# A fused hybrid decoder layer on eight cores: two query tiles and a gate tile loaded by quarters, shift tiles moved

**Trace summary.** One profiled execution on the slowest core, in us unless ns is written; L12 is line 12 of the kernel. 1 busy time (PEld: TensorE's weight loads), 2 busy tenths in 40 slices (PEclk: granted clock), 3 DMA queues, 4 the chain that ended last, 5 costly groups with the idle time before them and its releaser, 6 DMA issues.

```text
span 578.1 us, 9092 instructions; the slowest of 8 cores (568.3 to 578.1 us)
## 1 busy us (share of the span) xinstructions
PE 508.4 (88%) x2954; PEld 238.8 (41%) x2954; DVE 275.8 (48%) x521; ACT 190.6 (33%) x539; POOL 127.7 (22%) x142
## 2 busy tenths in 40 slices
PE   0335869998999997999999999999999999999992
PEld 0232433443444465444444344444444444444441
DVE  1333311455200025336455556567767756855553
ACT  0655422210000015045562433445455354122221
POOL 5111300100000003000100221220001534577772
PEclk9999779999999999699999999999999999999997
DMA  8999999999999929999996289099970970553313
GB/s 219 209 251 264 162 156 158 154 157 159 158 156 156 154 30 143 199 156 156 163 157 99 23 124 145 9 147 170 156 106 8 220 211 2 218 219 147 146 74 145
DMA packets 61568, 85.05 MB, mean 147 GB/s; under 512 B 1274, under 2 KB 57682, under 8 KB 58196
## 3 DMA queue, kind: packets, MB, share of 16 engines
q0 software_dynamic: 55728, 55.58, 69.9%
q1 hardware_dynamic: 4612, 28.33, 13.7%
q10 hardware_dynamic: 1184, 0.57, 0.6%
HBM read 131.66 MB, written 8.39 MB: 242 GB/s over the span
## 4 chain that ended last, share of the span: by engine, by line
PE 61%; DMA 17%; DVE 9%; issue 6%; ACT 3%; POOL 2%; DVEq 1%; ACTq 0%; POOLq 0%; SPq 0%
PE pp L849 59%; DMA ring<-w_ada 8%; DMA aT<-x 4%; DMA ring<-w_in 3%; DMA hTa<-ln_g 2%; ACT sb_P L547 2%; DVE tnha L598 2%; PE pp L971 1%; DVE pp L722 1%; DVE sb_nmax L730 1%; POOL hTa L444 1%; POOL aT L418 1%; DVE hTa L598 1%; DVE sb_lnst L795 1%; DVE aT L595 1%
## 5 line engine op out<-in xcount | busy, mean ns | idle before, releaser
L849 PE MATMUL pp<-hTa,ring 128*128 128x512 bf16 x768 | 180.7, 392 | 9.3 <-DMA ring<-w_in 4.2
L849 PEld LDWEIGHTS pp<-hTa,ring 128*128 128x128 bf16 x768 | 75.3, 100 | 107.5 <-issue 34.3
L849 PE MATMUL pp<-ring,aT 128*128 128x512 bf16 x512 | 113.3, 379 | 1.8 <-DVE mrow L598 1.3
L849 PEld LDWEIGHTS pp<-ring,aT 128*128 128x128 bf16 x512 | 49.1, 98 | 60.6 <-issue 4.2
L538 ACT ACTIVATE sb_P<-sb_P,sb_rden 128x128 bf16<-128x128 bf16 x128 | 40.9, 390 | 91.9 <-DVE sb_rden L737 91.9
L849 PE MATMUL pp<-ring,hTa 128*128 128x512 bf16 x256 | 57.6, 379 | 0.0
L547 ACT ACTIVATE sb_P<-pp,sb_nmax 128x129 bf16<-128x129 f32 x128 | 45.5, 370 | 29.8 <-DVE sb_nmax L730 29.8
L444 POOL TENSOR_TENSOR hTa<-hTa 128x512 f32<-128x512 f32 x31 | 50.9, 1662 | 13.3 <-DMA hTa<-x 9.1
L583 ACT ACTIVATE cacta<-hTa 128x512 bf16<-128x512 f32 x32 | 20.2, 631 | 65.1 <-POOL hTa L444 62.7
L896 PE MATMUL pp<-sb_ident,aT 128*128 128x128 bf16 x144 | 15.4, 294 | 26.9 <-DVE aT L595 25.4
L849 PEld LDWEIGHTS pp<-ring,hTa 128*128 128x128 bf16 x256 | 24.2, 98 | 31.6 <-issue 4.5
(11 more groups left out here) (136 smaller groups left out, 529.9 us busy)
## 6 DMA issues: line engine op xcount, KB each, us to landing
ring<-w_ada POOLq DMA_DIRECT2D x9, 2048.0 KB, 34.8
ring<-w_in POOLq DMA_DIRECT2D x8, 2048.0 KB, 48.1
aT<-x SPq DMA_DIRECT2D x9, 1024.0 KB, 11.6
ring<-w_out POOLq DMA_DIRECT2D x4, 2048.0 KB, 24.0
hTa<-x SPq DMA_DIRECT2D x8, 1024.0 KB, 5.3
y<-hTa SPq DMA_DIRECT2D x7, 1024.0 KB, 4.1
vn<-w_ada POOLq DMA_DIRECT2D x3, 2048.0 KB, 47.1
aT<-w_in POOLq DMA_DIRECT2D x1, 2048.0 KB, 66.3
```

The lines of the kernel that those rows point to most:

```text
L849: return e.matmul(out, lhsT=lhs, rhs=rhs, start=start, stop=stop)
```

**Timings so far.**

| | before |
|---|---|
| median of 3 runs | 581.12 us |
| lowest to highest | 577.86 to 582.68 us |
| the profiled execution | 579.67 us |
| its span on the slowest core (core 1) | 578.1 us |
| spans of the eight cores | 568.3 to 578.1 us |
| PE busy | 508.4 us, 88% |
| DVE busy | 275.8 us, 48% |
| ACT busy | 190.6 us, 33% |
| moved by DMA | 85.05 MB, mean 147 GB/s |
| chain that ended last | PE 61%, DMA 17%, DVE 9%, issue 6% |

**Reference program.**

```python
mod = silu(c) @ w_ada + b_ada                        # 2048 x 6144
shift, scale, gate = split(mod, 3)
h = rms_norm(x, norm_g) * (1.0 + scale) + shift
z = h @ w_in                                         # 2048 x 5376
q, k, v, g_attn, u, v_s, g_sgu = split(z)
attn = sliding_window_sink_attention(q, k, v, sinks) * silu(g_attn)
sgu = chunked_spatial_gating(u, v_s, ...) * silu(g_sgu)
x = x + gate * (concat(attn, sgu) @ w_out)
return rms_norm(x, final_g)
```

**Patch.** Tiles `q0`, `q1` and `ga0` are each loaded by four transfers of four chunks, each with a semaphore of its own. The quarters of `q0` and `q1` are issued between the scale tiles: `sc0`, first quarters, `sc1`, second quarters, and so on. The query parts then run chunk group by chunk group, eight parts for each `j`, with the row and the columns of the next scale tile between two such groups of parts on TensorE, and the scaling at the same place on VectorE and ScalarE. `u1` is issued ahead of `sh0`; the rows of `sh0` and `sh1` move from behind groups 9 and 12 to behind 12 and 14. The row of `sh3` and its columns move later in `V1`. `GA0` waits for its tile by quarters.

```diff
--- before.py
+++ after.py
@@ -30,7 +30,7 @@
 
 SHM, COM, GTM = 4, 5, 6
 
-SHIFT_AT = {9: 4, 12: 5, 16: 6}
+SHIFT_AT = {12: 4, 14: 5, 16: 6}
 GATE_AT = {23: 0, 28: 1, 30: 2, 33: 3}
 
 OUTS = [(b, h) for h in range(2) for b in range(3)] + [(b, h) for b in range(3, 8) for h in range(2)]
@@ -40,8 +40,7 @@
 
 
 
-PARTS = [(j, g) for j in range(2) for g in (0, 2, 1, 3)] + [(j, g) for j in range(2) for g in range(4, 8)]
-PARTS += [(2, g) for g in (0, 2, 1, 3, 4, 5, 6, 7)] + [(3, g) for g in (2, 3, 0, 4, 5, 1, 6, 7)]
+PARTS = [(j, g) for j in range(3) for g in (0, 2, 1, 3, 4, 5, 6, 7)] + [(3, g) for g in (2, 3, 0, 4, 5, 1, 6, 7)]
 SUMS = [(j, g) for j, g in PARTS if g >= 2]
 
 
@@ -240,23 +239,27 @@
     pool_mix, pool_ml, pool_a, pool_ft, pool_fr = sem("pool_mix"), sem("pool_mixlast"), sem("pool_resid"), sem("pool_ftmp"), sem("pool_frstd")
 
 
+
     def wcol(dram, c0, n=512):
         return dram[:, c0:c0 + n].rearrange("(k p) n -> p k n", p=128)
 
     XD = ((act_sq, 9), (dve_xn, 9))
     tiles = [("sc0", 1, ()), ("q0", 0, ()), ("sc1", 3, ()), ("q1", 2, ()),
              ("sc2", 1, ((pe_ada, 1),)), ("sc3", 5, ((act_sq, 9), (pe_su, 4))), ("u0", 4, XD),
-             ("sh0", 1, ((pe_ada, 3),)), ("u1", 3, ((pe_ada, 2),)), ("sh1", 5, ((pe_ada, 4),)),
+             ("u1", 3, ((pe_ada, 2),)), ("sh0", 1, ((pe_ada, 3),)), ("sh1", 5, ((pe_ada, 4),)),
              ("kv", 6, ((dve_sp, 36),)), ("sh2", 1, ((pe_ada, 5),)), ("sh3", 5, ((pe_ada, 6),)),
              ("ga0", 1, ((pe_ada, 7),)), ("ga1", 5, ((pe_ada, 8),)), ("g0", 0, ((pe_ada, 9),)),
              ("vs0", 3, ((pe_ada, 12),)), ("vs1", 2, ((pe_ada, 10),)), ("g1", 1, ((pe_g, done(GA0 + 3)),)),
              ("g2", 0, ((pe_ada, 14),)), ("gs0", 1, ((pe_ada, 15),)), ("g3", 0, ((pe_ada, 16),)),
              ("gs1", 0, ((pe_ada, 17),)), ("w0", 3, ((pe_g, done(GS0 - 1)),)), ("w1", 2, ((pe_g, done(GS0 - 1)),)),
              ("w2", 1, ((pe_g, done(GS0 + 3)),)), ("w3", 0, ((pe_g, done(OUT0 - 1)),))]
+    QUARTERED = ("q0", "q1", "ga0")
+    d_quarter = {name: [sem("d_%s_%d" % (name, j)) for j in range(4)] for name in QUARTERED}
     tile_at = {}
     uses = [0] * 7
     for name, slot, free in tiles:
-        uses[slot] += 1
+        if name not in QUARTERED:
+            uses[slot] += 1
         tile_at[name] = (slot, 16 * uses[slot], free)
     src_of = {}
     for j in range(4):
@@ -348,12 +351,23 @@
                     e.wait_ge(s, v)
                 e.dma_start(out=ring[slot], in_=src_of[name]).then_inc(d_ring[slot], 16)
 
+            def load_quarter(name, j):
+                slot, _, free = tile_at[name]
+                for s, v in free:
+                    e.wait_ge(s, v)
+                e.dma_start(out=ring[slot][:, 4 * j:4 * j + 4],
+                            in_=src_of[name][:, 4 * j:4 * j + 4]).then_inc(d_quarter[name][j], 16)
+
             e.memset(identf, 1.0).then_inc(pool_su, 1)
             e.wait_ge(pool_su, 1)
             e.affine_select(out=identf, in_=identf, pattern=[[-1, 128]], compare_op=ALU.is_equal, fill=0.0,
                             base=0, channel_multiplier=1).then_inc(pool_su, 1)
-            for name in ("sc0", "q0", "sc1", "q1"):
-                load(name)
+            load("sc0")
+            for j in range(2):
+                if j == 1:
+                    load("sc1")
+                load_quarter("q0", j)
+                load_quarter("q1", j)
             e.memset(onec, 1.0)
             e.memset(mhalf, -0.5).then_inc(pool_su, 1)
             e.memset(ssq, 0.0).then_inc(pool_su, 1)
@@ -388,7 +402,15 @@
                 o = gate_bc[:, sl(t, 512)]
                 e.tensor_tensor(out=o, in0=o, in1=modrow[:, t % 2], op=ALU.add).then_inc(pool_gt, 1)
 
-            for name in ("sc2", "sc3", "u0", "sh0", "u1", "sh1", "kv", "sh2", "sh3", "ga0", "ga1", "g0", "vs0", "vs1", "g1"):
+            for j in range(2, 4):
+                load("sc%d" % j)
+                load_quarter("q0", j)
+                load_quarter("q1", j)
+            for name in ("u0", "u1", "sh0", "sh1", "kv", "sh2", "sh3"):
+                load(name)
+            for j in range(4):
+                load_quarter("ga0", j)
+            for name in ("ga1", "g0", "vs0", "vs1", "g1"):
                 load(name)
             gate(0)
             load("g2")
@@ -503,13 +525,9 @@
             scale(0)
             e.wait_ge(pe_su, 4)
             copy(R.rearrange("p a b -> p (a b)"), pair(2), 0.5).then_inc(act_su, 1)
-            first_part(2)
-            first_part(3)
-            mod_row(1, SC0 + 2, bank(6))
-            scale(1)
-            for g in range(4, 8):
+            for g in range(2, 8):
                 first_part(g)
-            for j in range(2, 4):
+            for j in range(1, 4):
                 mod_row(j, SC0 + j + 1, bank(6))
                 scale(j)
             e.wait_ge(pe_g, done(0))
@@ -656,12 +674,10 @@
                         ALU.add).then_inc(dve_sp, 1)
 
             scale(0)
-            scale(1)
             for j in range(1, 4):
+                scale(j)
                 for g in range(2, 8):
                     add_part(j, g)
-                    if j < 3 and g == 6:
-                        scale(j + 1)
                 if j == 3:
                     e.wait_ge(pe_g, done(1))
                     ts(qT[:, 1], pair(1), 0.125, None, ALU.mult, ALU.bypass).then_inc(dve_q, 1)
@@ -850,7 +866,8 @@
 
             def tile(name):
                 slot, count, _ = tile_at[name]
-                e.wait_ge(d_ring[slot], count)
+                if name not in QUARTERED:
+                    e.wait_ge(d_ring[slot], count)
                 return ring[slot]
 
             e.wait_ge(pool_su, 2)
@@ -917,6 +934,7 @@
 
             def part_of(j, g):
                 w = tile("q%d" % (g // 4))
+                e.wait_ge(d_quarter["q%d" % (g // 4)][j], 16)
                 n = SUMS.index((j, g)) if g >= 2 else 0
                 for h in range(2):
                     b = 4 + h if g >= 2 else 2 * g + h
@@ -936,13 +954,12 @@
             for i, (j, g) in enumerate(PARTS):
                 if i == 1:
                     e.wait_ge(act_su, 3)
-                if i == 4:
+                if i == 8:
                     scale_row(1)
                     scale_cols(1)
-                if g == 6 and 1 <= j < 3:
-                    scale_row(j + 1)
-                if g == 7 and 1 <= j < 3:
-                    scale_cols(j + 1)
+                if i in (16, 24):
+                    scale_row(i // 8)
+                    scale_cols(i // 8)
                 part_of(j, g)
 
             def scores(i):
@@ -1034,6 +1051,8 @@
                 begin(g)
                 for kc in range(16):
                     if g == GA0:
+                        if kc % 4 == 0:
+                            e.wait_ge(d_quarter[name][kc // 4], 16)
                         shifted(e, kc)
                     for h in range(2):
                         m = mm(bank(2 * pr(g) + h), w[:, kc, sl(j)], hT[:, kc, 128 + h * 512:640 + h * 512],
@@ -1073,12 +1092,11 @@
             begin(V1)
             for b in range(4, 8):
                 m = vblock(b, bank(2 * pr(V1), 128 * (b - 4), 128 * (b - 3)))
-                if b == 4:
+                if b == 6:
                     row("sh3", cact, 6, 3, False)
-                if b == 6:
-                    e.wait_ge(dve_mod, 8)
-                    cols(SHM, 0, 4).then_inc(pe_mt, 1)
             m.then_inc(pe_g, 1)
+            e.wait_ge(dve_mod, 8)
+            cols(SHM, 0, 4).then_inc(pe_mt, 1)
             e.wait_ge(dve_mod, 10)
             e.wait_ge(dve_sp, 36)
             row("q0", shc, 4, 1, True, False)
```

**After the run.** New time over old: 0.9932, so faster.

| | before | after |
|---|---|---|
| median | 579.67 us (10 runs) | 576.04 us (10 runs) |
| ratio after to before | | 0.9932, 95% interval 0.9909 to 0.9955 |
| the profiled execution | 579.67 us | 575.57 us |
| spans of the eight cores in it | 568.3 to 578.1 us, mean 574.2 | 566.3 to 573.8 us, mean 569.9 |

The change makes the kernel 0.7% faster. (In one of the ten runs after, the cores of one die ran at a lower clock, and it took 661.92 us; such runs are left out of all ratios here.)

The account below looks back on a forecast made before the run. TensorE was taken as the bound, held up by late tiles and scaling from 67 to 146 us. Gains of 3 - 1 + 3 = 5 us plus 1 us for the clock dip gave 581.1 - 6 = 575 us, range 569 to 582.

Parts of the forecast that it names:

- The gate wait goes: Ahead of GA0: the tile's first quarter lands long before its last, so the 3.17 us wait goes; counted as 3 us.
- the lost clock dip: Behind the GA0 wait: with shorter idle the dip in clock may go too, counted as 1 us.
- The u groups begin 3 us sooner: End of the query stage: parts take 77.5 us instead of 79.2 and start earlier, so u groups begin about 3 us sooner.
- forecast near 94: Scale tile loads: the tile that landed at 107.4 behind four tiles now has three ahead and lands near 94 us.
- The start of the parts: Start of the query parts: first quarters are there before the first scaling, so the start moves 1 us earlier.
- that sum: Query parts: 256 matmuls 56 us, small gaps 3, low clock 4, boundaries 14.4, given as 77.5 us.
- The strongest counter-case: Query part boundaries: two more 12 us clock dips cost about 5 us each, about 587 us; slower by over 1%: 0.09.
- Moving the row of the fourth shift tile costs 1 us: In V1: moving the sh3 row costs about 1 us, subtracted from the gain.
- The GA0 tile, issued 3 us sooner: GA0 tile load: everything up to GA0 shifts 3 us, so the tile is issued 3 us sooner and needs 18.76 us.
- The gain lasts to the end: Behind GA0: loads of later tiles have room and TensorE bounds the rest, so the 6 us gain lasts.

**Why the prediction was right in direction and off in size.**

The forecast was 575 us, 6 us less than 581.1; the kernel took 576.04 against 579.67, a ratio of 0.9932 (0.9909 to 0.9955), which is worth 3.9 us. That the time came out within 1 us of the forecast is in part luck: the kernel before took 1.45 us less over ten runs than over the three from which the forecast started. The gain stayed under 1%, to which the forecast gave 0.41, against 0.50 for more. The main cause of the gain is the gate tile loaded by quarters. Before, TensorE waited for the whole tile ahead of the first gate group (GA0), 2.5 us in the mean of eight cores, and on some ran at the lower clock behind the wait. Loading that tile by quarters and changing nothing else gave a ratio of 0.9884 (0.9835 to 0.9934); the changed kernel with the gate tile whole had 1.0078 (1.0048 to 1.0108). The main cause that it is not more: the three borders between the groups of query parts, where row, columns and scaling of the next scale tile now stand exposed (one of them stood exposed before too). With them hidden between the parts the changed kernel had 0.9707 (0.9666 to 0.9748).

**The gate wait goes (3 us forecast): right.** It was 3.17 us on the core that was read, 2.5 in the mean of the cores, and 0 after. The forecast's 1 us for the lost clock dip was right too, in the mean of the cores: from GA0 to the first scores it takes 12.8 us, against 13.8. On core 1, the slowest before, it was 12.9 against 17.8. The Trainium skill, "DMA: Bandwidth & Descriptors", section "Why a DMA increments its semaphore by 16 and not by 1", says that only the full count means that all data has landed and that an intermediate value doesn't tell which bytes have. No run here waited for a partial count. What the traces show is the use of a semaphore for each quarter: in the changed kernel with the tile whole TensorE stood up to 10.0 us ahead of GA0, with four quarters it stood on no core.

**The u groups begin 3 us sooner, because the query parts take 77.5 us: this step failed.** They began 0.5 us later (146.9 against 146.4 in the mean). The tiles came as forecast: the third scale tile landed at 93.9 us on core 1 (forecast near 94), and no part waits for a tile. The start of the parts was underrated, 2.5 us sooner instead of 1. But the parts take 82.0 us, not 77.5 (the forecast's terms add up to 77.4). On core 1 the terms of that sum are: 256 matmuls 56 us, as forecast; three borders 4.37, 4.43 and 4.43 us, together 13.2 instead of 14.4; small gaps 4.2 instead of 3, as what is left of the 82.0; and work at the lower clock 8.6 us instead of 4. That last one is the term that was mis-sized: 64 matmuls in 16.59 us, 32 in 8.51, 32 in 9.72 and 12 in 4.33, where 0.218 us each would be 13.95, 6.98, 6.98 and 2.62. Only the first two lie where the clock was low before too.

**The strongest counter-case, that the borders drop the clock: its mechanism was real.** The forecast kept it out of the sum and put it at 587 us, though 581.1 and two dips of 5 us less the 5 us gained make 586. In the stretch from 105 to 120 us all eight cores had a granted clock of 1.00 before; after, six had 0.77 to 0.81. Exposing two borders in the kernel before cost 4.2 us of idle time and 4.6 us of slower work, 1.5% of the time. The size of the case was overrated: behind the second and third border of the changed kernel the low clock cost 2.7 and 1.7 us on core 1, not 5 us each. The earlier start, 2.5 us in the mean, paid for about half of that, and the gate wait did the rest. Of the clock, the Trainium skill, "TensorE: Matmul & The Clock Gate", section "What's actually happening", says that it has two levels, 1.2 and 2.4 GHz, set by how busy the array has lately been. The runs agree: a matmul of 512 columns took 0.218 us in the stretches at full clock and 0.442 us behind the longest gate wait (9.99 us, changed kernel with the gate tile whole), and the clock falls at the borders, which hold 2.3 to 2.4 us of idle time in two pieces and two bursts of thin matmuls (16 with 32 output rows, 8 with one column) of about 1 us each. The bursts alone don't do it: in the kernel before, two of the three pairs stood between full matmuls, and from 107 to 146 us core 1 had a clock of 1.00.

**Moving the row of the fourth shift tile costs 1 us: wrong in sign.** It saves 0.6 us. From k and v to the shift correction it takes 19.9 us, against 20.6. VectorE empties the V1 group before it takes up the shift columns, so with the columns behind V1 that copy overlaps them; the wait ahead of the correction fell from 1.55 to 0.84 us on core 1. There is a second part that the forecast had at nothing. The first rows of the correction, on core 7 before and then after:

```profile
225.16 3.54 PE L849 MATMUL pp<-ring,sb_shc 128*32 128x512 bf16 x32 [1.55 <-DVE sb_shc L592]
```

```profile
220.98 1.91 PE L865 MATMUL pp<-ring,sb_shc 128*32 128x512 bf16 x32 [0.84 <-DVE sb_shc L610]
```

Before, three of the eight cores took 3.5 to 3.6 us for these 32 matmuls, after none, which is another 0.6 us in the mean. Over all kernels measured, 2 of 40 cores had the slow stretch with the shorter wait and 10 of 24 with the longer one.

**"The GA0 tile, issued 3 us sooner": this failed too, and it hid a cost.** On core 1 it was issued at 213.32 us, against 212.48. The third shift tile was issued at 162.14 us before and at 183.53 after; with the rows of the first two shift tiles moved back, its slot is free later and the DMA queue runs dry (0 GB/s from 180 to 185 us, against 148 before). The shift moves alone lengthened the wait for the whole gate tile from 2.5 to 5.2 us in the mean, and that kernel took 1.003 (1.0004 to 1.0055) of the time. In the changed kernel the quarters hide all of it.

**The gain lasts to the end: right.** From the first group of the second gate tile on, the kernels need 309.3 us before and 309.4 us after in the mean of the cores.

**What to carry to other kernels.**

Splitting a load pays where an engine stands in front of the whole tile and needs it chunk by chunk; one tile split at the right place gave here what splitting three gave. When work is regrouped so that each group depends on a fresh small chain over three engines (row, copy, columns, scaling), start that chain one or two parts before the group ends: two such chains exposed cost 8.8 us, half of it as clock. Before moving a consumer back, ask which load waits for its slot; the price appears several tiles later.

**What the runs showed of the hardware that was not expected.**

- The granted clock fell at borders with only short idle pieces (0.9 and 1.45 us) around thin matmuls: 32 matmuls behind one took 9.72 us (changed kernel) and 10.02 us (borders exposed in the kernel before), against about 7.0 at the full clock. Whether the idle pieces alone would do it, without the thin matmuls, no run tells.
- A whole tile issued into a queue that had run dry took longer to land than the step between tiles in the full queue. The gate tile issued at 212.48 us on core 1, with the DMA nearly idle from 203 to 212 us (4 GB/s), landed 18.76 us later (15.6 to 20.3 us on the eight cores), while tiles in the full queue followed each other at about 13.4 us (107.4 to 134.2 us for two tiles). In the changed kernel the third shift tile, which met an idle queue too, took 13.9 to 17.4 us. What makes up the rest wasn't looked into.
- Issuing the gate tile as four quarters occupies GpSimd's queue for 2.97 us instead of 1.14 us.
